# Two pooled groups mixed between the diagonal products, and w_out begun with their weight tile

### Which function is being tuned?

```python
def mixer_layer(x, conv_hist, pool_hist, pos0, norm_g, w_in, conv_w, conv_b, ln_g, ln_b, pool_w, pool_scale, w_out):
    h = rms_norm(x, norm_g)
    u = jnp.einsum('bld,de->ble', h, w_in)
    a = u[..., :CONV_CH] * jax.nn.sigmoid(u[..., CONV_CH:2 * CONV_CH])
    c, new_conv = conv_group(conv_hist, a, conv_w, conv_b, ln_g, ln_b)      # 31 taps, layer norm, silu
    z, new_pool = pool_group(pool_hist, u[..., 2 * CONV_CH:], pos0, pool_w, pool_scale)  # 4 groups, one 128x128 product each
    mix = jnp.einsum('ble,ed->bld', jnp.concatenate([c, z], axis=-1), w_out)
    return x + mix, new_conv, new_pool
```

### Which lines change?

The four weights of the pooled groups are loaded before the diagonal matrices are made instead of after. TensorE mixes groups 0 and 1 between the first and the second set of diagonal products, group 2 after the second, and group 3 after the first weight tile of w_out(0, 0); the six products that fed nothing (`warm_mixers`) are gone. Later, w_out(0, 1) runs whole and w_out(2, 0) by half before the turns of blocks 1 and 2, and their turns back stand after the other half of w_out(2, 0). ScalarE and VectorE take the split of the pooled groups, the fourth weight tile, the addition of block 0 and the normalizations in a new order. GpSimd's program is the same.

```diff
--- before.py
+++ after.py
@@ -53,7 +53,7 @@
 NST, NPST = len(STATES), 2
 STATE_STORES = NST + 1
 ST_BANK = [5, 2, 6, 7]
-Z_BANK = [6, 7, 0, 1]
+Z_BANK = [0, 1, 6, 7]
 
 TB_ORDER = [2, 0, 1]
 OUT_BANK = [2, 4, 0]
@@ -780,6 +780,8 @@
                     act.activation(p_sample(g, PHIST, DSEQ), ps[:, bank, SEQ:TOK], ACT.Copy)\
                        .then_inc(S["p_done"], 1)
 
+                act.dma_start(pool_w[:, :].rearrange("p (g d) -> p g d", g=NCB),
+                              a["pool_w"][l].rearrange("g c d -> c g d")).then_inc(S["poolw_loaded"], 16)
                 diagonals(0, 0, 10)
 
                 act.wait_ge(lo_ready[2], GEN_WIN[l][2] + 1)
@@ -790,8 +792,6 @@
                 sigmoid(3)
                 diagonals(1, 0, TAPS)
 
-                act.dma_start(pool_w[:, :].rearrange("p (g d) -> p g d", g=NCB),
-                              a["pool_w"][l].rearrange("g c d -> c g d")).then_inc(S["poolw_loaded"], 16)
 
                 def bias(c):
                     return prm[:, C_CB + 4 * l + c:C_CB + 4 * l + c + 1]
@@ -812,10 +812,15 @@
                     act.wait_ge(S["c_done"], NTB * l + i + 1)
                     act.activation(ht_view(a_hi, TB_ORDER[i], 0), y_all(i), ACT.Copy).then_inc(S["c_hi"], 1)
 
+                def z_high(g):
+                    act.wait_ge(S["z_done"], 4 * l + g + 1)
+                    act.activation(a_hi[:, (4 + g) * TOK:(5 + g) * TOK], ps[:, Z_BANK[g], 0:TOK], ACT.Copy,
+                                   scale=prm[:, C_PS + 4 * l + g:C_PS + 4 * l + g + 1]).then_inc(S["z_hi"], 1)
                 for i in range(NPST, NST):
                     copy_state(i)
+                z_high(0)
+                z_high(1)
                 make_hi(act, WOUT_SLOT[2], GEN_WOUT[l][2])
-                make_hi(act, WOUT_SLOT[3], GEN_WOUT[l][3])
 
                 def prompt_y(c):
                     return act.activation(y_cols[:, c * TOK:c * TOK + SEQ], prompt_psum(c), ACT.Identity,
@@ -827,10 +832,9 @@
                 for c in range(NCB):
                     ins = act.activation(y_sb(0, c), sample_psum(c), ACT.Identity, bias=bias(c))
                 ins.then_inc(S["y_ready"], 1)
-                for g in range(NCB):
-                    act.wait_ge(S["z_done"], 4 * l + g + 1)
-                    act.activation(a_hi[:, (4 + g) * TOK:(5 + g) * TOK], ps[:, Z_BANK[g], 0:TOK], ACT.Copy,
-                                   scale=prm[:, C_PS + 4 * l + g:C_PS + 4 * l + g + 1]).then_inc(S["z_hi"], 1)
+                z_high(2)
+                z_high(3)
+                make_hi(act, WOUT_SLOT[3], GEN_WOUT[l][3])
                 normalize(0)
                 gain_silu(0)
                 for i in range(2):
@@ -841,10 +845,10 @@
                 act.wait_ge(S["conv_step"], CONV_STEPS * (l + 1))
                 prompt_y(2)
                 prompt_y(3).then_inc(S["y_ready"], 1)
+                act_square(act, n + 1, 0)
                 normalize(1)
                 normalize(2)
                 gain_silu(1)
-                act_square(act, n + 1, 0)
                 gain_silu(2)
                 if l == 0:
                     act_hT(act, n + 1, 0)
@@ -1207,23 +1211,26 @@
                 gated(l, 3)
                 dve.wait_ge(S["gated"], 4 * l + 4)
                 two = lambda t, n: conv(l, (2, False, 4 + t, 4 + t + n), (3, False, t, t + n))
-                two(0, 15)
-                for g in range(NCB):
+                def z_low(g):
                     dve.wait_ge(S["z_hi"], 4 * l + g + 1)
                     o = (4 + g) * TOK
                     dve.scalar_tensor_tensor(out=a_lo[:, o:o + TOK], in0=ps[:, Z_BANK[g], 0:TOK],
                                              scalar=prm[:, C_PS + 4 * l + g:C_PS + 4 * l + g + 1],
                                              in1=a_hi[:, o:o + TOK].bitcast(F32), op0=ALU.mult,
                                              op1=ALU.subtract).then_inc(S["z_lo"], 1)
-                    if g < 2:
-                        two(15 + g, 1)
-                two(17, 1)
+                two(0, 9)
+                z_low(0)
+                z_low(1)
+                two(9, 5)
+                z_low(2)
+                two(14, 1)
+                z_low(3)
                 moments(l, 0)
-                two(18, 2)
+                two(15, 1)
                 shift(l, 0)
-                two(20, 4)
+                two(16, 6)
                 c_low(l, 0)
-                two(24, 3)
+                two(22, 5)
                 conv(l, (3, False, 27, TAPS))
 
                 def add(i):
@@ -1239,22 +1246,22 @@
                     else:
                         expert_lo(MAIN[0], i)
                 n = 2 * l + 1
+                add(0)
+                mean_square(n, 0)
                 moments(l, 1)
                 moments(l, 2)
                 shift(l, 1)
+                norm_row(n, 0)
                 shift(l, 2)
-                early_lo(0)
-                add(0)
                 c_low(l, 1)
-                mean_square(n, 0)
-                norm_row(n, 0)
-                c_low(l, 2)
                 if l:
                     dve.wait_ge(S["rw_loaded"], 16)
                     g = prm[:, C_NF:C_NF + KD].unsqueeze(2).to_broadcast([P, KD, NE])
                     dve.tensor_tensor(rw[:, :].rearrange("p (k e) -> p k e", e=NE),
                                       rw_raw[:, :].rearrange("p (k e) -> p k e", e=NE), g, ALU.mult)\
                        .then_inc(S["rw_ready"], 1)
+                early_lo(0)
+                c_low(l, 2)
                 early_lo(1)
                 if l == 0:
                     dve_hT(n, 0)
@@ -1817,47 +1824,46 @@
 
                 pe.wait_ge(S["hist_ready"], 2 * NCB * (l + 1))
                 conv_samples(0)
-                pe.wait_ge(S["gated"], 4 * (l + 1))
-                for i in range(NPST, NST):
-                    states(i)
-                conv_samples(1)
                 pe.wait_ge(S["poolw_loaded"], 16 * (l + 1))
 
                 def mix(g):
-                    pe.wait_ge(S["st_copied"], NST * l + NPST + min(g, 1) + 1)
+                    if g >= 2:
+                        pe.wait_ge(S["st_copied"], NST * l + NPST + g - 1)
                     pe.wait_ge(S["z_in"], 4 * l + g + 1)
                     pe.matmul(ps[:, Z_BANK[g], 0:SEQ], pool_w[:, g * P:(g + 1) * P],
                               pext(g)[:, PHIST:PHIST + SEQ], start=True, stop=True)
                     pe.matmul(ps[:, Z_BANK[g], SEQ:TOK], pool_w[:, g * P:(g + 1) * P],
                               p_sample(g, PHIST, DSEQ), start=True, stop=True).then_inc(S["z_done"], 1)
-                def warm_mixers(n):
-
-                    w = w_hi[:, WOUT_SLOT[0] * TILE:WOUT_SLOT[0] * TILE + 256]
-                    for _ in range(n):
-                        pe.matmul(ps[:, 5, 0:256], w[:, 0:P], w, start=True, stop=True)
-                for g in range(NCB):
-                    mix(g)
+                mix(0)
+                mix(1)
+                pe.wait_ge(S["gated"], 4 * (l + 1))
+                for i in range(NPST, NST):
+                    states(i)
+                conv_samples(1)
+                mix(2)
+                for g in range(2):
+                    pe.wait_ge(S["z_lo"], 4 * l + g + 1)
+                w_out(0, 0, (0,))
+                mix(3)
                 turn_y(0)
-                pe.wait_ge(lo_ready[WOUT_SLOT[0]], GEN_WOUT[l][0] + 1)
-                warm_mixers(6)
-
-                for g in range(NCB):
+                for g in range(2, NCB):
                     pe.wait_ge(S["z_lo"], 4 * l + g + 1)
-                w_out(0, 0)
+                w_out(0, 0, (1,))
                 turn_back(0)
                 w_out(1, 0)
                 pe.wait_ge(S["c_lo"], NTB * l + 1)
-                w_out(0, 1, (0,))
+                w_out(0, 1).then_inc(S["y_blk"], 1)
+                w_out(2, 0, (0,))
                 turn_y(1)
                 turn_y(2)
-                w_out(0, 1, (1,)).then_inc(S["y_blk"], 1)
+                w_out(2, 0, (1,)).then_inc(S["wout_used"], 1)
                 turn_back(1)
                 turn_back(2)
-                w_out(2, 0).then_inc(S["wout_used"], 1)
+                if l == 0:
+                    pe_hT(2 * l + 1, 0)
                 if l == 0:
                     pe.wait_ge(S["c_lo"], NTB * l + 2)
                     w_out(1, 1).then_inc(S["y_blk"], 1)
-                    pe_hT(2 * l + 1, 0)
                 else:
                     pe_xT(0)
                     pe.wait_ge(S["c_lo"], NTB * l + 2)
```

### What did one profiled run look like?

One profiled execution on the slowest core, in us unless ns is written; L12 is line 12 of the kernel. 1 busy time (PEld: TensorE's weight loads), 2 busy tenths in 40 slices (PEclk: granted clock), 3 DMA queues, 4 the chain that ended last, 5 costly groups with the idle time before them and its releaser, 6 DMA issues.

```text
span 1307.9 us, 15663 instructions
## 1 busy us (share of the span) xinstructions
PE 1278.1 (98%) x6174; PEld 1078.2 (82%) x6175; DVE 989.5 (76%) x1048; ACT 801.4 (61%) x816; POOL 186.7 (14%) x181
## 2 busy tenths in 40 slices
PE   7999999999999999999999999999999999999996
PEld 7987888888888998888788888888888888888885
DVE  5996533333334997879889889889888888888895
ACT  5664433332224566577777777777777777777772
POOL 3862200000001864400000000000000000000120
PEclk9999999999999999999999999999999999999998
DMA  9336895343242127499999999999999999999991
GB/s 295 129 90 209 317 409 190 129 128 128 96 154 63 68 86 250 159 402 387 392 396 389 389 386 381 391 376 383 388 362 394 392 373 390 382 370 377 385 388 55
DMA packets 180126, 373.73 MB, mean 286 GB/s; under 512 B 6802, under 2 KB 60498, under 8 KB 180036
## 3 DMA queue, kind: packets, MB, share of 16 engines
q1 hardware_dynamic: 168452, 336.30, 71.0%
q0 software_dynamic: 9376, 34.26, 6.9%
q10 hardware_dynamic: 2224, 2.18, 0.5%
HBM read 346.35 MB, written 26.82 MB: 285 GB/s over the span
## 4 chain that ended last, share of the span: by engine, by line
PE 89%; DVE 4%; ACT 4%; DMA 2%; POOL 1%; issue 0%; SPq 0%; ACTq 0%; DVEq 0%; POOLq 0%
PE ps L343 28%; PE ps L345 28%; PE ps L344 28%; DVE w_lo L320 2%; PE ps L1589 1%; ACT diag L770 1%; DMA raw<-in_moe_w_gate 1%; DVE ps L1020 1%; PE ps L1470 1%; POOL w_lo L320 1%; PE ps L1540 1%; ACT w_hi L316 1%; DMA ext<-in_norm_mix 1%; PE ps L1621 0%; PE ps L1497 0%
## 5 line engine op out<-in xcount | busy, mean ns | idle before, releaser
L320 DVE TENSOR_TENSOR w_lo<-raw,w_hi 128x2048 fp32r<-128x2048 f32 x300 | 685.6, 2290 | 119.5 <-ACT w_hi L676 77.8
L676 ACT ACTIVATE w_hi<-raw 128x2048 fp32r<-128x2048 f32 x264 | 505.9, 1918 | 147.4 <-PE ps L345 127.7
L343 PE MATMUL ps<-w_hi,xT_hi 128*128 128x512 f32 x704 | 279.8, 397 | 0.5 <-DVE xT_lo L1101 0.5
L345 PE MATMUL ps<-w_hi,xT_lo 128*128 128x512 f32 x704 | 274.9, 390 | 0.0
L344 PE MATMUL ps<-w_lo,xT_hi 128*128 128x512 f32 x704 | 274.1, 389 | 0.0
L345 PEld LDWEIGHTS ps<-w_hi,xT_lo 128*128 128x128 f32 x704 | 132.1, 188 | 28.7
L343 PEld LDWEIGHTS ps<-w_hi,xT_hi 128*128 128x128 f32 x704 | 132.2, 188 | 26.5 <-DVE xT_lo L1101 0.7
L344 PEld LDWEIGHTS ps<-w_lo,xT_hi 128*128 128x128 f32 x704 | 132.4, 188 | 26.1
L343 PE MATMUL ps<-w_hi,a_hi 128*128 128x512 f32 x360 | 141.7, 394 | 4.5 <-DVE a_lo L1214 3.9
L345 PE MATMUL ps<-w_hi,a_lo 128*128 128x512 f32 x360 | 140.3, 390 | 0.0
L344 PE MATMUL ps<-w_lo,a_hi 128*128 128x512 f32 x360 | 140.1, 389 | 0.0
(11 more groups left out here) (207 smaller groups left out, 1511.6 us busy)
## 6 DMA issues: line engine op xcount, KB each, us to landing
raw<-in_moe_w_down SPq DMA_DIRECT2D x88, 1024.0 KB, 7.8
raw<-in_moe_w_gate SPq DMA_DIRECT2D x80, 1024.0 KB, 7.7
raw<-in_moe_w_up SPq DMA_DIRECT2D x80, 1024.0 KB, 7.5
x_rows<-ext POOLq DMA_DIRECT2D x6, 2048.0 KB, 24.7
raw<-in_w_in SPq DMA_DIRECT2D x11, 1024.0 KB, 8.3
raw<-in_dense_w_gate SPq DMA_DIRECT2D x11, 1024.0 KB, 5.5
raw<-in_dense_w_up SPq DMA_DIRECT2D x11, 1024.0 KB, 5.4
raw<-in_dense_w_down SPq DMA_DIRECT2D x11, 1024.0 KB, 5.7
```

The source lines that it names most:

```text
L320: dve.tensor_tensor(slot(w_lo, s), slot(raw, s), slot(w_hi, s).bitcast(F32), ALU.subtract)\
L343: pe.matmul(out, lh, rh, start=start, stop=False)
L345: return pe.matmul(out, ll, rh, start=False, stop=stop)
L676: act.activation(slot(w_hi, s), slot(raw, s), ACT.Copy).then_inc(hi_ready[s], 1)
```

### How long did it take before?

| | us |
|---|---|
| time, median of 3 | 1311.28 |
| time of the profiled execution | 1309.78 |
| its span | 1307.9 |
| TensorE busy in the span | 1278.1 (98%) |
| VectorE busy | 989.5 (76%) |
| ScalarE busy | 801.4 (61%) |
| GpSimd busy | 186.7 (14%) |
| TensorE busy in 60 to 92 us (32 us) | 30.06 |
| TensorE busy in 92 to 131 us (39 us) | 38.16 |
| TensorE busy in 465 to 490 us (25 us) | 23.06 |
| TensorE busy in 490 to 505 us (15 us) | 14.24 |
| TensorE busy in 505 to 545 us (40 us) | 39.48 |
| mean granted clock of TensorE | 0.995 |

### What was predicted before the run?

TensorE was taken to set the end in both layers' mixers. Layer 0 about 2.8 us later, layer 1 about 6.4, the expert stage absorbing perhaps 2: net +7.2 us, 1318.5 us, range 1310.5 to 1322.5.

### What happened to the run time?

The kernel needs nearly the same time, 0.49% more.

The changed kernel takes 1315.96 us (median of 5 runs, 1315.87 to 1318.62) where the kernel before takes 1309.94 us (5 runs, 1308.18 to 1311.34): slower, by a ratio of 1.0049 with a 95% interval of 1.0036 to 1.0062. The profiled executions differ by as much: spans of 1314.1 and 1307.9 us. First the page of the changed kernel: busy microseconds, share of the span, instructions.

What follows compares the result with a forecast made beforehand.

Steps and rivals of the forecast that it cites:

- An early gain of near 1.7 us a layer: Mixer's first half: six idle products and a 1.94 us wait go, some 2.7 us; about 1 us idle stays.
- GpSimd's tile in layer 1 stays near 505 us and TensorE waits about 4 us: Layer 1, fourth weight tile's low part: GpSimd's order unchanged, tile wanted earlier; about 4 us wait, under 0.5 in layer 0.
- 2.4 us of wait at the turn back of block 2, 2.8 us at the product after it, in each layer: Mixer's second half: idle 2.4 us at the turn back, 2.8 us at w_out(1, 1), for normalizations of blocks 1 and 2.
- block 1's way to its low part, 4.2 us: From normalizing block 1 to its low part: 1.28 + 1.51 + 0.63 + 0.69 us; before, 5.5 us of products covered it.
- Layer 0 ends 2.8 us later: End of layer 0: early gain less the later waits, summed to about 2.8 us later.
- Layer 1 ends 6.4 us later: End of layer 1: early gain less the later waits, with GpSimd's tile, summed to about 6.4 us later.
- The expert stage may absorb 2 us, since it waits for weights at its start: Start of the expert stage: its wait for weights may take up 2 us of the layers' delay.
- The other side: Normalization of blocks 1 and 2 ready before TensorE wants it; only 1.7 us a layer gained, 1308 us; faster given 0.15.

Runs made afterwards that it cites:

- the first half alone: Changed kernel with the mixer's second half back in its old order; early pooled groups, split first weight tile and missing idle products stay: 1311.0 us, ratio 1.0008.

### Why was the prediction right, and where it was off?

The main cause of the loss is the new order of the second half of the mixer: laid alone on the kernel before it takes 1318.3 us (ratio 1.0066), while the first half alone takes 1311.0 us (ratio 1.0008). Within it, most of the loss is a wait of TensorE for one weight tile in layer 1, 3.91 us where it was 0.65, and the half clock behind it: with GpSimd's seven router loads moved behind that tile's low part the kernel took 1310.91 us instead of 1315.96. The rest is VectorE's row normalization of block 0 ahead of block 2's shift, the small step from which block 2's normalization starts: moved behind it, 1313.37 us. With both, 1307.45 us.

The forecast was 1318.5 us (1310.5 to 1322.5), 7.2 us above the 1311.28 us it started from. Measured were 1315.96 us, 6.0 us above 1309.94 us. Point by point:

- **An early gain of near 1.7 us a layer** (the products that fed nothing and most of the wait for the pooled low parts go, about 1 us of wait stays). Right: block 0 is turned back 1.64 us earlier in layer 0, and the wait that stays is 0.94 us.
- **GpSimd's tile in layer 1 stays near 505 us and TensorE waits about 4 us.** Right in the mechanism and the wait, 3.91 us: GpSimd's program is unchanged, and the seven issues take 4.1 us of it (497.66 to 501.78). The tile came at 506.36 instead of 504.60 us, 1.35 us of that because the layer started later. The Trainium skill says, in "Perfetto Trace Analysis", section DMA Optimizations, that balancing transfers over the engines that can start them may help where making their descriptors is the bottleneck. No run here shows that: what helped was another place for the loads in GpSimd's own order, and another engine was not tried.
- **2.4 us of wait at the turn back of block 2, 2.8 us at the product after it, in each layer.** The mechanism was right, the sizes were not: 1.81 and 1.25 us. The step that failed is the sum of block 1's way to its low part, 4.2 us, in which a table load of 1.28 us stood: the way took 2.8 us (115.93 to 118.72), and that is nearly all of the difference between 2.8 and 1.25 us. ScalarE loads that table once, ahead of block 0's silu (at 94.95 us in layer 0), and not again for blocks 1 and 2: their silu begins right behind the normalization. The same could be read in the trace before, where block 1's silu follows at 110.14 us with no load between. The Trainium skill says in "ScalarE: Activation LUTs", section Table sets: the hidden batching unit, that tables come in by sets and not by function; the trace agrees, in that each mixer has one load ahead of block 0's silu and none ahead of the later two. Why the first wait was 1.81 and not 2.4 us stays open, since the prediction does not say from which terms it took 2.4.
- **Layer 0 ends 2.8 us later.** Mis-sized: 1.38 us, by the waits just named. The sum does not close either: 1.7 us off and 2.4 and 2.8 us on make 3.5 us, and the prediction does not name the other 0.7; the kernel before had a wait of 0.63 us ahead of the turn of block 1 for the dense stage, which is gone in the changed one. TensorE's idle time between 69 us and the turn of block 1 grew from 2.77 to 4.43 us, of which 0.7 us of dropped idle products come off again; some 0.4 us are not in these waits.
- **Layer 1 ends 6.4 us later.** Right in size (6.68 us: 8.06 less 1.38), but by luck, since errors cancel. The terms as named (1.7 us off, 4, 2.4 and 2.8 us on) make 7.5 us and not 6.4, the waits at the normalizations were smaller (1.80 and 1.25 us), and a cost was missing: behind the wait of 3.91 us the granted clock stood at 0.50 (1.2 instead of 2.4 GHz) from 507.4 to 510.8 us, and the products there started 0.43 us apart instead of 0.23. With the wait filled by idle products the clock stayed at 1.00 and the way to the first expert product was 1.64 us shorter. In the trace 1.65 us come off, and 3.26 (the wait of 3.91 less the 0.65 of before), 1.80, 1.25 and 1.64 us come on, 6.3 us together; 0.4 us are not explained. The Trainium skill says in "TensorE: Matmul & The Clock Gate", Part 1: The HAM clock gate, that the array's clock is gated to half after idleness and released by activity; the trace agrees.
- **The expert stage may absorb 2 us, since it waits for weights at its start.** 1.6 us came back, but not for that reason: in both kernels TensorE waits there just as long (1.94 and 1.93 us). Before the change it went on at half clock behind this wait, and after it at full clock. In all eight traces of this case TensorE waits 1.7 to 1.9 us there; from the product behind the wait to the next chunk's turn it takes 23.9 us in the three where the clock fell (the kernel before and each half of the change alone), and 22.3 us in the other five. So this term too came out near its size by luck. It belongs to the profiled executions; that it is so in every run was not shown.
- **The other side, 1308 us if only the early gain showed.** The condition did not hold in the change. The two edits that brought it nearer gave 1307.45 us, 2.05 us under the kernel before in the same comparison and not 3.4, with 1.02 and 1.35 us of wait left ahead of block 1's product in the two layers; and of the 2.2 us between the traces 1.5 us lie in the expert stage, behind the wait where the clock fell before and did not fall here.

### To carry to other kernels

When products are moved ahead of a wait, look up for each operand they need when its maker is done, on the maker's own queue: here the products that were to cover one wait needed a tile that GpSimd made only after a row of unrelated small loads, so the cover became a longer wait. Work that had cost little where it stood (a wait of 0.65 us behind the loads, none seen for the row normalization of block 0) became dear when the new order made its engine the one waited for; putting it behind the wanted result gave back all the loss and a part of the change's gain. And a chain that sits between a turn and a turn back needs enough independent products between them: count what covers it after the move, not before.

### What did the runs show that was not expected?

The clock also fell behind waits much shorter than 3.9 us, and not each time. In the kernel before, it stood at 0.50 behind a wait of 1.94 us at 629 us. With the first half alone it was 0.60 in the mean from 506 to 510 us, behind a wait of 2.46 us and one of 0.33. With GpSimd's seven loads moved, it was 0.56 from 115.5 to 119 us, behind a wait of 1.80 us, where the changed kernel had the same wait (1.81 us) and kept 1.00. The stretch of the run with the loads moved (stretch, length, busy us and instructions of PE, PEld, DVE, ACT, POOL, granted clock, DMA share, GB/s):

```profile
115.50:119.00 3.50, 3.13 (x13) 2.74 (x14) 1.09 (x2) 3.47 (x10) 0.00 (x0) 0.56 0.00 0
```

So a wait of about 2 us costs between its own length and about 1.6 us more (8 products about 0.2 us late each in the kernel before, from 630.2 to 633.6 us), and two traces of kernels that differ elsewhere can differ by that much at an unchanged place. It differs between executions of one kernel too: of the five of the changed kernel, three with a mean granted clock of 0.996 took 1315.87 to 1315.96 us, one with 0.993 took 1317.04 and one with 0.991 took 1318.62 us.
